# A 23rd place in a ring of expert weights, and a new order of the last pair's products

## What was changed

The ring gets a 23rd place, `split`, whose two halves lie in two pieces of memory that are free when it is first filled: the first in a joined tile `fixed` that holds the router's weights, a gain and the constants (its first 1024 columns are no longer read by then), the second in the last tile of `x2`, whose rows stand in PSUM. Parts that fall on it are loaded as two transfers and read through a new function `weights`, which finds the columns in one half or the other. The order of the places is changed, so parts fall on other places than before. Part 22 is loaded when the residual is done and the first gather has landed. The load of a down part of pairs 13 to 15 waits in addition for the down product of the pair four before. The gather of pair 15 goes to another buffer, which overlaps the memory of the last `zt` tile, so SP waits for the turn of pair 15 ahead of the last two loads. And the order of the last pair's products is changed on TensorE and VectorE.

```diff
-        ring = (part0 + [behind[4], behind[3]] + part1 + [slot2a[:, i_ * PART:(i_ + 1) * PART] for i_ in range(2)]
-                + behind[0:3] + [slot2c[:, :], slot2d[:, :], slot2e[:, :]])
+        split = (fixed[:, 0:PART // 2], place_at(YB + 3 * D, "slot2f", PART // 2)[:, :])
...
+        ring = (part0 + [behind[4]] + part1 + [slot2a[:, i_ * PART:(i_ + 1) * PART] for i_ in range(2)]
+                + [behind[3]] + behind[0:3] + [slot2c[:, :], slot2d[:, :], slot2e[:, :], split])
...
+        def weights(n, m, e, a, b):
+            at = ring[EXTRA[2 * m + e] if n is None else place_of[n, m, e]]
+            if at is not split:
+                return at[:, a:b]
+            return at[a // D][:, a % D:a % D + b - a]
...
             def load_part(q):
 
                 pair, m, e = order[q]
-                sp.dma_start(ring[q % R], (g_rows, u_rows, d_rows)[m][:, 2 * pair + e, :]).then_inc(m_in[pair % 4][m], 16)
+                if ring[q % R] is split:
+                    load_half(q, 0)
+                    load_half(q, 1)
+                else:
+                    sp.dma_start(ring[q % R], (g_rows, u_rows, d_rows)[m][:, 2 * pair + e, :]).then_inc(m_in[pair % 4][m], 16)
...
             load_part(20)
+            sp.wait_ge(s["x2_done"], 2 * NT)
+            sp.wait_ge(s["gathered0"], 16)
+            load_part(22)
...
             for q in range(R + 2, 6 * PAIRS):
                 n, m, _ = order[q - R]
                 used(m, n)
+                later, m, e = order[q]
+                if later >= LAST - 1 and (m, e) == (2, 0):
+                    used(2, later - 4)
                 load_part(q)
...
                 if t == NT - 1:
+                    sp.wait_ge(s["lx_done"], 4)
                     sp.dma_start(gfin, norm_final.partition_broadcast(P)).then_inc(s["gain_in"], 16)
...
             to_tokens(0, 1, 0, 1, True).then_inc(s["comb_done"], 1)
+            to_tokens(0, 1, 3, 7, False)
             last_turn_h(1)
-            to_tokens(0, 1, 3, 7, False)
-            last_down(1, 0)
             pe.wait_ge(s["f_acc"], 3)
             to_tokens(0, 1, 1, 0, True).then_inc(s["comb_done"], 1)
             pe.wait_ge(s["f_acc"], 4)
             to_tokens(0, 1, 2, 1, True).then_inc(s["comb_done"], 1)
-            last_down(1, 1)
+            last_down(1)
...
             last_hidden(1)
-            last_turned(1)
             accumulate(3, 2, 0, 0)
             accumulate(4, 0, 1, 1)
+            last_turned(1)
             accumulate(5, 1, 1, 0)
             accumulate(6, 2, 1, 1)
```

More of the change, by code:

```diff
@@ L130, in place_at @@
                 return gap.enter_context(nc.sbuf_tensor(name, [P, width], dt))
-        rw = sb("rw", [P, KC, NG + EXPERTS])
-        gn = sb("gn", [P, GV])
-        cst = sb("cst", [P, CONST_W])
+        GN_AT = KC * (NG + EXPERTS)
+        CST_AT = GN_AT + GV
+        fixed = sb("fixed", [P, CST_AT + CONST_W])
+        rw = fixed[:, 0:GN_AT].rearrange("p (c n) -> p c n", c=KC)
+        gn, cst = fixed[:, GN_AT:CST_AT], fixed[:, CST_AT:]
         K = {n: cst[:, a:b] for n, (a, b) in CONST.items()}
@@ L287, in hybrid_encoder @@
         at_the_end = {place_of[w_] for w_ in order[6 * LAST:]}
-        assert len(place_of) == 6 * PAIRS and not at_the_end & (set(EXTRA) | set(range(8, 16)))
+        assert len(place_of) == 6 * PAIRS and not at_the_end & (set(EXTRA) | set(range(7, 15)))
         assert all(n_ >= LAST for n_, _, _ in order[6 * LAST:])
@@ L291, in hybrid_encoder @@
         ZERO_PIECES = 2 * NT
-        arrived = {(n_, m_): sum(32 if q_ in HALVED else 16 for q_, (p_, w_, _) in enumerate(order)
+        arrived = {(n_, m_): sum(32 if q_ in HALVED or ring[q_ % R] is split else 16 for q_, (p_, w_, _) in enumerate(order)
                                  if w_ == m_ and p_ % 4 == n_ % 4 and p_ <= n_) for n_ in range(PAIRS) for m_ in range(3)}
+        assert all(arrived[LAST - 1, m_] == 128 for m_ in range(3)) and (LAST - 1) % 4 == 1
         xg_in, xg_extra, xg_last = (place_at(a_, n_, D)[:, :] for a_, n_ in
-                                    ((XL + D, "xg"), (MG, "xg_extra"), (YA + WSLOT + NT * 2 * D + D, "xg_last")))
+                                    ((XL + D, "xg"), (MG, "xg_extra"), (YA + WSLOT + (NT - 1) * 2 * D, "xg_last")))
         xg = [xg_in, xg_in, xg_extra]
@@ L417, in unit_used, with down_rows @@
                 eng.wait_ge(s["out_used"], j + 1)
[L420 to L424, removed]
+        def weights(n, m, e, a, b):
[3 more added lines that the diff above has]
+            return at[a // D][:, a % D:a % D + b - a]
+        def down_rows(n, e, j, f):
+            return weights(n, 2, e, j * D + f * 512, j * D + (f + 1) * 512)
         g_rows = e_gate.rearrange("e (p c) n -> p e (c n)", p=P)
@@ L554, in load_half @@
                 cols = slice(h * PART // 2, (h + 1) * PART // 2)
-                sp.dma_start(ring[q % R][:, cols], (g_rows, u_rows, d_rows)[m][:, 2 * pair + e, cols]).then_inc(m_in[pair % 4][m], 16)
+                sp.dma_start(split[h] if ring[q % R] is split else ring[q % R][:, cols], (g_rows, u_rows, d_rows)[m][:, 2 * pair + e, cols]).then_inc(m_in[pair % 4][m], 16)
             sp.wait_ge(s["lo_done"], LOWS)
@@ L587, in _ @@
             sp.wait_ge(s["merged"], KC)
-            load_part(7)
+            load_part(15)
             def store_rows(t):
@@ L1229, in gate_or_up @@
                         ins = mm(bank[2][e * SLOTS:(e + 1) * SLOTS, m * FE:(m + 1) * FE], xgT[:, c, e * SLOTS:(e + 1) * SLOTS],
-                                 gu[m][e][:, c], start=(c == 0), stop=(c == KC - 1), skip_group_check=True)
+                                 weights(own, m, e, c * FE, (c + 1) * FE), start=(c == 0), stop=(c == KC - 1), skip_group_check=True)
                     if c == KC - 1 or (halved and c == KC // 2 - 1):
@@ L1250, in down @@
                             ins = mm(bank[4 + f][e * SLOTS:(e + 1) * SLOTS, :], hT[:, j, e * SLOTS:(e + 1) * SLOTS],
-                                     dn[e][:, j, f * 512:(f + 1) * 512], start=(j == 0), stop=(j == 1), skip_group_check=True)
+                                     down_rows(own, e, j, f), start=(j == 0), stop=(j == 1), skip_group_check=True)
                     ins.then_inc(s["dn_done"], 1)
@@ L1315, in last_turn_h, with last_down @@
                 ins.then_inc(s["lht_done"], 1)
-            def last_down(i, f):
+            def last_down(i):
                 own, k, loads = weights_of(LAST + i)
-                _, dn = slot_views(own)
                 pe.wait_ge(s["lhT_done"], i + 1)
                 pe.wait_ge(m_in[k][2], loads(2))
[L1322 to L1326, removed]
+                for f in range(2):
+                    for j in range(2):
+                        for e in range(2):
+                            ins = mm(bank[4 + f][e * SLOTS:(e + 1) * SLOTS, :], hT[:, j, e * SLOTS:(e + 1) * SLOTS],
+                                     down_rows(own, e, j, f), start=(j == 0), stop=(j == 1), skip_group_check=True)
+                    ins.then_inc(s["ldn_done"], 1)
             def to_tokens(i, f, tt, at, first):
@@ L1345, in _ @@
             last_turn_h(0)
-            for f in range(2):
-                last_down(0, f)
+            last_down(0)
             pe.wait_ge(s["ltab_done"], NT)
```

14 lines of the change are left out of this document (6 added, 8 removed).

## What the kernel has to compute

```python
def hier_moe(x, w_rg, b_rg, w_re, b_re, w_gate, w_up, w_down):
    """Top-1 group, then top-2 experts within the group; weight = p(group) * renormalised p(expert)."""
...
    for gi in range(N_GROUPS):
        h = jax.nn.silu(jnp.einsum('td,edf->tef', xt, w_gate[gi])) * jnp.einsum('td,edf->tef', xt, w_up[gi])
        out = out + jnp.einsum('tef,efd->td', h * combine[:, gi, :, None], w_down[gi])
    return out.reshape(b_, s, d)
```

## The kernel as it stood

| | us |
|---|---|
| median of 3 runs | 609.76 (609.38 to 609.82) |
| the profiled execution | 609.59 |
| its span | 607.8 |
| TensorE busy | 577.5 (95%) |
| VectorE busy | 260.4 (43%) |
| ScalarE busy | 215.2 (35%) |
| GpSimd busy | 59.4 (10%) |
| mean rate of the transfers | 256 GB/s (155.78 MB) |

### Profiler output for the unedited kernel

How to read it: one execution, slowest core, us unless ns; L and a number is a source line. 1 busy time by engine, 2 the same in 40 slices (tenths; PEclk the granted TensorE clock), 3 DMA queues, 4 the chain that set the end, 5 groups by cost and what they waited for, 6 DMA issues and landing times.

```text
span 607.8 us, 8710 instructions
## 1 busy us (share of the span) xinstructions
PE 577.5 (95%) x3444; PEld 435.8 (72%) x3445; DVE 260.4 (43%) x584; ACT 215.2 (35%) x437; POOL 59.4 (10%) x104
## 2 busy tenths in 40 slices
PE   7999999999999999999999998999999998777895
PEld 4978989878788888888888865667666665444452
DVE  4645677655545755434362574121112111113245
ACT  6634657556786523322341341111111111111113
POOL 3010000001000001100000102022121212102001
PEclk9999999999999999999999999999999999999999
DMA  8365130802232212288889585999999999999994
GB/s 299 87 209 185 44 113 2 316 31 70 71 104 71 55 50 70 85 314 294 310 321 396 216 305 199 373 423 423 424 422 424 424 422 426 423 424 424 423 418 163
DMA packets 58715, 155.78 MB, mean 256 GB/s; under 512 B 8220, under 2 KB 38324, under 8 KB 46512
## 3 DMA queue, kind: packets, MB, share of 16 engines
q1 hardware_dynamic: 53936, 145.74, 62.6%
q0 software_dynamic: 4720, 9.45, 4.1%
q10 hardware_dynamic: 16, 0.00, 0.0%
HBM read 147.31 MB, written 15.75 MB: 268 GB/s over the span
## 4 chain that ended last, share of the span: by engine, by line
PE 79%; SPq 7%; DMA 6%; DVE 4%; ACT 2%; issue 1%; POOL 1%; DVEq 0%; POOLq 0%; ACTq 0%
PE mid_rows L791 17%; PE last_rows L791 16%; PE bank L1229 12%; PE bank L791 7%; SPq L542 7%; DMA slot2e<-expert_w_up 5%; PE mid_rows L1250 5%; PE bank L784 5%; PE bank L1305 2%; PE mid_rows L926 2%; PE last_rows L849 2%; PE mid_rows L1324 1%; PE mid_rows L849 1%; PE bank L1331 1%; PE bank L904 1%
## 5 line engine op out<-in xcount | busy, mean ns | idle before, releaser
L1896 DVE TENSOR_TENSOR w_low<-w,w_high 128x1024 fp32r<-128x1024 f32 x32 | 39.2, 1225 | 78.5 <-ACT w_high L1510 78.5
L1229 PE MATMUL bank<-slots,xgT 128*64 128x256 f32 x544 | 62.1, 381 | 4.5 <-DMA slots<-expert_w_up 3.5
L1229 PEld LDWEIGHTS bank<-slots,xgT 128*64 128x64 f32 x544 | 43.4, 137 | 22.7 <-DMA slots<-expert_w_up 5.3
L1510 ACT ACTIVATE w_high<-w 128x1024 fp32r<-128x1024 f32 x32 | 33.7, 1054 | 48.6 <-PE last_rows L791 48.6
L2251 DVE TENSOR_SCALAR y<-mid_rows,slot_weights 128x512 f32<-128x512 f32 x14 | 10.5, 751 | 89.2 <-PE mid_rows L1250 89.2
L1685 ACT ACTIVATE y<-mid_rows,slot_weights 128x512 f32<-128x512 f32 x14 | 9.6, 687 | 85.6 <-PE mid_rows L1250 57.2
L1679 ACT ACTIVATE h_silu<-bank 128x256 f32<-128x256 f32 x14 | 5.4, 384 | 68.0 <-PE bank L1229 68.0
L791 PE MATMUL mid_rows<-x_high,w_high 128*128 128x512 f32 x72 | 28.7, 398 | 0.0
L791 PE MATMUL mid_rows<-x_high,w_low 128*128 128x512 f32 x72 | 28.1, 391 | 0.0
L791 PE MATMUL mid_rows<-x_low,w_high 128*128 128x512 f32 x72 | 28.1, 390 | 0.0
L2241 DVE TENSOR_TENSOR h_sb<-h_silu,bank 128x256 f32<-128x256 f32 x14 | 5.9, 421 | 50.6 <-ACT h_silu L1679 50.6
(11 more groups left out here) (424 smaller groups left out, 1376.4 us busy)
## 6 DMA issues: line engine op xcount, KB each, us to landing
slots<-expert_w_gate SPq DMA_DIRECT2D x18, 1024.0 KB, 13.9
slots<-expert_w_up SPq DMA_DIRECT2D x18, 1024.0 KB, 20.7
slots<-expert_w_down SPq DMA_DIRECT2D x16, 1024.0 KB, 28.8
slot2b<-expert_w_down SPq DMA_DIRECT2D x11, 1024.0 KB, 28.0
w<-w_in SPq DMA_DIRECT2D x16, 512.0 KB, 3.6
slot2b<-expert_w_gate SPq DMA_DIRECT2D x6, 1024.0 KB, 13.5
w<-w_in SPq DMA_DIRECT2D x7, 840.0 KB, 4.7
slot2b<-expert_w_up SPq DMA_DIRECT2D x5, 1024.0 KB, 24.0
```

Source lines behind the costliest of these rows:

```text
L1229: ins = mm(bank[2][e * SLOTS:(e + 1) * SLOTS, m * FE:(m + 1) * FE], xgT[:, c, e * SLOTS:(e + 1) * SLOTS], gu[m][e][:, c], start=(c == 0), ...
L1510: A(wh2[:, u % 2, :], raw2[:, u % 2, :], ACT.Copy).then_inc(s["hi_done"], 1)
L1896: V.tensor_tensor(wl2[:, u % 2, :], raw2[:, u % 2, :], wh2[:, u % 2, :].bitcast(F32), ALU.subtract).then_inc(s["lo_done"], 1)
```

## Expected

The prediction took the weight stream to bound the kernel until 565.3 us, then TensorE. From 609.59 it subtracted 2.2 (early part), added 0.6 (split parts) and subtracted 1.2 (tail): 606.8 us, range 605.4 to 609.0.

## Timing with the edit

The edit saved 0.64% of the run time.

The changed kernel takes 605.13 us (median of 5 runs, 605.01 to 606.98), the kernel before beside it 609.39 (5 runs). The ratio is 0.9936, with an interval of 0.9926 to 0.9947: faster by 3.9 us, between 3.2 and 4.5. The forecast started from 609.59, though, and the kernel before took 609.39 this time; as a gain the range is 0.6 to 4.2 us, and the 3.9 lies in it, near its upper end. A second measurement beside the last experiments gave 605.18 (5 runs) against 609.54, ratio 0.9929 (0.9916 to 0.9942). So the question left is why it gained about 4 us (4.3 by the medians) and not the 2.8 of the sum.

The account below looks back on a forecast made before the run.

Parts of the forecast that it names:

- What bounds the kernel: Whole kernel: the saturated weight stream until pair 14's up weights land at 565.3 us, then TensorE sets the pace.
- The 23rd part: Behind the first gather: part 22 loads early into nearly idle DMA time, gaining 2.2 us (1.8 to 2.47).
- Split parts later: Saturated stream: parts 45, 68 and 91, loaded as two half-row transfers each, cost 0.6 us together (0 to 4.5).
- The second gather: Early stretch: queued behind part 22, it may hold TensorE 1 to 2 us, but this is covered; cost 0.
- The cover that the forecast named: TensorE waits longer for weights later and the queue stays filled, hiding the second gather's delay; without it, 2 us.
- More waits on SP: Loads of pairs 13 to 15 and the last loads: added waits on SP hold nothing up; cost 0.
- The tail: Last pair's products: the new order removes most of TensorE's 1.13 us wait for VectorE, gaining 1.2 us (1.1 to 1.4).
- A: Rival on the kernel's end: late expert rows or last down weights bind, so the tail gives nothing; 608.0 us, chance 0.13.
- B: Rival at 374 to 386 us: half-row transfers limit the engines, so early part 22 gains nothing; 609.0 us, chance 0.12.
- C: Rival in the full queue: half-rows are slow there too, up to 1.49 us per part; 611.1 us, chance 0.12.
- D: Rival in the stream: each further transfer pays a fixed 1.6 us, three cost 4.8; 611.0 us, chance 0.03.

Follow-up runs that it names:

- after: The changed kernel itself, with the whole change, against the kernel before: 605.13 us, ratio 0.9936; measured again as a control: 605.18 us.

## Looking back

### Why the prediction was right in direction and short in size

*What bounds the kernel* held: the weight stream up to the up weights of pair 14, then TensorE's own order. Both parts of the change acted where the forecast put them.

*The 23rd part*, 2.2 us (1.8 to 2.47): too small. The ring as a whole, its three split parts included, gave 2.5 (607.01 against 609.49, and 607.72 against 605.18), so the term without them is near 2.65; in the profiled runs before and after the up products of pair 14 even start 2.8 apart. The step that failed is the price of the half-rows: at 265 GB/s part 22 was to spill 0.7 us into the work behind it. It did spill (it landed at 379.5, 1.8 us behind the first release), but that cost nothing: with the two halves one right behind the other the engines moved 303 and 404 GB/s from 376 to 380 us, and the released halves behind them landed after 5.6 and 6.5 us (medians). The rate of the earlier trace rows was taken as one of half-rows, and the runs contradict that: from 376 to 380 us SP's queue holds nothing but halves in the changed kernel too; with whole parts in place of those of parts 23 and 24 the bytes are the same (348 against 351 GB/s), and in the full queue halves run at 417. What makes the rate low isn't shown. That the queue was short doesn't settle it either: with part 22 late, six halves stood in it and moved at 283 and 223. "At most one part" was about right as a bound.

*Split parts later*, 0.6 us (0 to 4.5): too large. At the 0.05 us of the run in which all were split, three cost 0.15.

*The second gather*, 0: held. It took 5.3 us to land instead of 3.7, and so came at 381.4, 1.3 us ahead of the turn. The cover that the forecast named was not needed.

*More waits on SP*, 0: held as far as can be seen; nothing in the chain of waits stands behind them.

*The tail*, 1.2 us (1.1 to 1.4): the mechanism held step by step, the size was too small. In the profiled runs it is 8.02 - 6.45 = 1.57, by medians 1.8 to 1.9 (1.1 to 2.3 by the interval of the run with the new order alone). The sum took the instructions' shown lengths one behind the other, drains included: 1.70 for six token products where 1.45 passed between the first and the turn, and 0.47 for a turn whose successor starts 0.15 later.

So the three terms, 2.2 - 0.6 + 1.2 = 2.8, measured 2.65 - 0.15 + 1.8 = 4.3. All three were off on the same side, and the lower end of the prediction's own range (2.47 + 1.4 gained, nothing lost: 605.7, where it has 605.6) did not hold that.

*Rivals.* A (the tail gives nothing) is refuted by the run with the new order alone. Its margin was thin, though: the first load of the scattered rows was issued at 565.6 and took 18.9 us to land, so they came at 584.5, and VectorE took them at 584.68. B (the early transfer moves nothing) is refuted by the late part 22, 3.6 us slower, though an early half gave nothing at pair 14 in the profiled run. C and D (half-rows or transfers dear in the full queue) are refuted by 0.05 us a part, against 1.49 and 1.6.

Left open is why halves that TensorE releases into an almost empty queue, four before and six with part 22 late, get 220 to 330 GB/s there when part 22 hasn't gone ahead whole. The order of even and odd halves was not tried.

### What to carry to other kernels

Look for the last stretch in which the DMA engines are idle before a saturated stream, and put one whole transfer there, ahead of the release and behind the small transfer that the release itself waits for: by the medians the 2.5 us were gone with half of it held back, and 2.1 of them with the same load 9 us sooner, ahead of that small transfer. The longer ring that did not load earlier was worth nothing here. In a hand-written tail, count from start to start of the rows, not with the shown lengths, whose ends overlap: here the lengths gave 1.1 us where 1.6 were measured.

### What the runs showed of the hardware that was not expected

A transfer of 512 KiB in half-rows takes 3.7 us alone in SP's empty queue, and its twin right behind it lands 1.5 us later; in the full queue a part in two such transfers costs 0.05 us more than a whole one.

TensorE's clock fell to the 1.2 GHz level behind waits of 2.2 and 2.4 us in the profiled runs without halves at the first release and with part 22 ahead of the first gather, in the first at a price of 1.7 us for 32 products (5.36 instead of 3.67). Behind a wait of 2.26 us in the profiled run of after, at the same place, it stayed at 2.4 GHz and the products took 3.67. Two further traces show that the length of the wait alone doesn't decide it. In the run with the new order alone the clock fell behind waits of 2.03 and 2.01 us (at 514.90 and 531.22, 5.36 us for the 32 products each time), and in the second run of after it stayed up behind one of 2.22 us (at 527.99). What does decide it was not settled.

The price depends on the place. Those two falls cost the run with the new order alone nothing that shows: TensorE waits for weights again behind them, and the up products of pair 14 start at 565.24, before at 565.45. The fall at the up products of pair 14 itself, behind which TensorE sets the pace, cost its 1.7 us in full. So a wait at a stream's end can cost more than its length.
